# Decoder trunk on eight cores: own buffers for the last sample jobs, output weights in four pieces without a barrier, and another order in the last down projection

## The edit

It does four things. The last four jobs (92 to 95) get Kx and Vx buffers of their own in room that is free by then, loaded in unit 22. `w_o` is laid out in DRAM in four column blocks of 256, loaded as four transfers at the first four key sums of unit 23, and each is waited for by itself. The barrier is gone for TensorE, the projection's first four blocks ("wo", 0, 0 to 3) stand among the steps of unit 23, and the first piece of x for the residual comes in two halves. In the last down projection, piece 2 is three blocks ahead of piece 3 and its final norm and stores stand among piece 3's blocks; that projection has four weight buffers.

```diff
+def last_down_steps(s):
+    out, behind = [], []
+    pairs = [(2, 0), (2, 1), (2, 2)] + [x for f in range(5) for x in ((3, f), (2, f + 3))] + [(3, f) for f in range(5, KC)]
+    for p, f in pairs:
+        if p == 2:
+            out += [("dnT", 1, f)] + [("resT", 1)] * (f == KC - 1)
+        out.append(("dn", 1, p, f))
+        out += behind
+        behind = [("sum", s, p, f)]
+        if (p, f) == (3, 5):
+            out += [("rstd", s, 2), ("sumT", s), ("rstdT", s)] + [("y", 2, c) for c in range(4)] + [("yT",)]
+        elif (p, f) == (3, 6):
+            out += [("y", 2, c) for c in range(4, KC)]
+    return out, behind
...
-    order = [("x0",)] + order[:12] + [("x1",)] + order[12:] + [("woT",)]
+    order = order[:10] + [("x0",)] + order[10:24] + [("x1",)] + order[24:] + [("woT",)]
...
-            steps, left = down_steps(l, h, s)
+            steps, left = last_down_steps(s) if (l, h) == (1, 1) else down_steps(l, h, s)
...
-    order += left + [("sumT", "fin"), ("rstdT", "fin"), ("yT",)]
-    for p in (2, 3):
-        order += final_chunks(p)
-    return order
+    return order + left + final_chunks(3)
...
+    for f, after in ((0, ("V", 23, 6)), (1, ("S", 23, 8)), (2, ("F", 7, 3)), (3, ("F", 7, 4))):
+        ORDER.insert(ORDER.index(after) + 1, ("wo", 0, f))
...
+        def job_buffer(n):
+            return n % 2 if n < JOBS - 4 else 4 + n - (JOBS - 4) if n < JOBS - 2 else 2 + n % 2
...
+        def down_buffer(q):
+            return q % 2 if q < 24 else q % 4
...
             def wo(p, f):
+                if p == 0 and f % 2 == 0:
+                    pe.wait_ge(*wo_ld[f // 2].at(f // 2))
+                if f == 0:
+                    pe.wait_ge(*ot_done.at((7, p)))
                 ps = fill(("wo", p, f))
...
-            for w in attention_end():
-                pe.wait_ge(*w)
             for w in sc.drained(sc.holds[4]) + sc.drained(sc.holds[5]) + nd.drained(nd.holds[6]) + nd.drained(nd.holds[7]):
                 pe.wait_ge(*w)
             mm.numbers = [0, 1, 2, 3, 4]
-            pe.wait_ge(*wo_ld.at("wo"))
...
+            def residual(key, p, f, l, gj):
+                dve.wait_ge(*mm.full.at(key))
+                if key[0] == "wo" and f == 0:
+                    dve.wait_ge(*xr_ld[p].at("h0" if p == 0 else p))
+                elif key == ("wo", 0, 4):
+                    dve.wait_ge(*xr_ld[4].at("h1"))
...
             for step in DRAINS:
-                if step[0] == "rs":
+                if step[0] == "wo":
+                    residual(step, step[1], step[2], 0, 16)
+                elif step[0] == "rs":
...
             def load_keys(n):
...
-                if n >= 2:
+                if n >= JOBS - 2:
+                    pool.wait_ge(*mm.full.at(("v", 22, len(V_GROUPS[1]) - 1)))
+                elif n >= JOBS - 4:
+                    pool.wait_ge(*sc.full.at((22, 8)))
+                elif n >= 2:
                     pool.wait_ge(*sc.full.at(("xs", n - 2)))
-                pool.dma_start(out=Kx[n % 2][:], in_=ckT[n]).then_inc(*kx_ld[n % 2].tick(n))
+                pool.dma_start(out=Kx[job_buffer(n)][:], in_=ckT[n]).then_inc(*kx_ld[job_buffer(n)].tick(n))
...
-                            pool.dma_start(out=wo_sb[:], in_=w_o).then_inc(*wo_ld.tick("wo"))
+                    if step[1] == 23 and step[2] < 4:
+                        q = step[2]
+                        pool.dma_start(out=wo_sb[:, q, :, :], in_=w_o[q]).then_inc(*wo_ld[q].tick(q))
...
+                elif step == ("V", 22, 3):
+                    for n in (JOBS - 2, JOBS - 1):
+                        load_keys(n)
+                        load_values(n)
+                elif step == ("V", 22, 7):
+                    for n in (JOBS - 4, JOBS - 3):
+                        load_keys(n)
+                        load_values(n)
...
-                if q >= 2:
-                    pool.wait_ge(*down_used(q - 2))
-                pool.dma_start(out=wd[q % 2][:], in_=w_down[q // 16, q % 8]).then_inc(*wd_ld[q % 2].tick(q))
+                if q in (26, 27):
+                    pool.wait_ge(*quad_used(q + 16))
+                elif q >= 2:
+                    pool.wait_ge(*down_used(q - 2 if q < 26 else q - 4))
+                b = down_buffer(q)
+                pool.dma_start(out=wd[b][:], in_=w_down[q // 16, q % 8]).then_inc(*wd_ld[b].tick(q))
...
             sp.wait_ge(*mm.full.at(("v", 23, len(V_GROUPS[0]) - 1)))
-            sp.dma_start(out=xr[:, :, 0:512], in_=xT[:, :, 2048:2560]).then_inc(*xr_ld[0].tick(0))
+            sp.dma_start(out=xr[:, 0:4, 0:512], in_=xT[:, 0:4, 2048:2560]).then_inc(*xr_ld[0].tick("h0"))
+            sp.wait_ge(*nd.full.at((23, 2)))
+            sp.dma_start(out=xr[:, 4:8, 0:512], in_=xT[:, 4:8, 2048:2560]).then_inc(*xr_ld[4].tick("h1"))
...
-        w_o=np.asarray(inp["w_o"][0], f), w_gate=np.asarray(inp["w_gate"], f), w_up=np.asarray(inp["w_up"], f),
+        w_o=np.ascontiguousarray(np.asarray(inp["w_o"][0], f).reshape(8, 128, 4, 256).transpose(2, 1, 0, 3)), w_gate=np.asarray(inp["w_gate"], f), w_up=np.asarray(inp["w_up"], f),
```

More of the change, by code:

```diff
@@ L390, in emit @@
     eedge = din("eedge", [16, 32, 32])
-    w_o = din("w_o", [D, D]).rearrange("(s p) f -> p s f", p=128)
+    w_o = din("w_o", [4, 128, 8, 256])
     w_gate = din("w_gate", [2, D, FF])
@@ L461, in emit @@
     wq = [hi.alloc("wq0", [128, KC, 384], BF16)]
+    m_psb7 = hi.mark()
     psb.append(hi.alloc("psb7", [128, 2, 512], BF16))
@@ L507, in emit @@
     wst.append(hi.alloc("wst3", [128, KC, 512], BF16))
+    hi.off = hi.lo + KC * NCOL * 4
+    Kx += [hi.alloc(f"Kx{i}", [128, 4, 128], BF16) for i in (2, 3)]
+    Vx += [hi.alloc(f"Vx{i}", [128, 4, 128], BF16) for i in (2, 3)]
+    assert hi.off <= m_psb7
+    hi.off = m_psb7 + 2048
+    Kx += [hi.alloc(f"Kx{i}", [128, 4, 128], BF16) for i in (4, 5)]
+    Vx += [hi.alloc(f"Vx{i}", [128, 4, 128], BF16) for i in (4, 5)]
+    assert hi.off <= m_psb7 + 8192
     hi.off = m_vst1
@@ L514, in emit @@
     hi.off = m_hiB + 30016
-    wo_sb = hi.alloc("wo_sb", [128, 8, D], BF16)
+    wo_sb = hi.alloc("wo_sb", [128, 4, 8, 256], BF16)
     hi.release(m_hiB)
@@ L526, in emit @@
     wd = [hi.alloc(f"wd{i}", [128, NJ, 128], BF16) for i in range(2)]
+    m_gsb = hi.mark()
+    for i in range(2):
+        hi.off = m_w + 8192 * i
+        wd.append(hi.alloc(f"wd{2 + i}", [128, NJ, 128], BF16))
+    hi.off = m_gsb
     gsb = [hi.alloc(f"gsb{i}", [128, 512], F32) for i in range(2)]
@@ L699, in emit @@
         half_sum, p_sum = steps("half_sum"), steps("p_sum")
-        s_out, kx_ld, vx_ld = steps("s_out", 16), loads("kx_ld", 2), loads("vx_ld", 2)
+        s_out, kx_ld, vx_ld = steps("s_out", 16), loads("kx_ld", 6), loads("vx_ld", 6)
         sb_ld, smp_dve, smp_act = steps("sb_ld", 16), steps("smp_dve"), steps("smp_act")
-        wo_ld, xr_ld, xrT_ld = steps("wo_ld", 16), loads("xr_ld", 4), steps("xrT_ld", 16)
+        wo_ld, xr_ld, xrT_ld = loads("wo_ld", 4), loads("xr_ld", 5), steps("xrT_ld", 16)
         t_full, t_act, t_dve = steps("t_full"), steps("t_act"), steps("t_dve")
@@ L708, in emit @@
         eh_ld, eh_exp = steps("eh_ld", 16), steps("eh_exp")
-        wg_ld, wu_ld, wd_ld = loads("wg_ld", 2), loads("wu_ld", 2), loads("wd_ld", 2)
+        wg_ld, wu_ld, wd_ld = loads("wg_ld", 2), loads("wu_ld", 2), loads("wd_ld", 4)
         wdw_ld, ext_ld, ext_st, convT_st = steps("wdw_ld", 16), loads("ext_ld", 2), loads("ext_st", 2), steps("convT_st", 16)
@@ L921, in job_scores @@
                 pe.wait_ge(*mm.act.at(("s", v)))
-                pe.wait_ge(*kx_ld[n % 2].at(n))
+                pe.wait_ge(*kx_ld[job_buffer(n)].at(n))
                 for c in range(4):
-                    ins = pe.matmul(ps[:, c:c + 1], Kx[n % 2][:, c, :], qs_st[:, g * 8 + slot, b + c:b + c + 1], start=True, stop=True)
+                    ins = pe.matmul(ps[:, c:c + 1], Kx[job_buffer(n)][:, c, :], qs_st[:, g * 8 + slot, b + c:b + c + 1], start=True, stop=True)
                 ins.then_inc(*sc.full.tick(("xs", n)))
@@ L932, in job_values, with fill, wo @@
                 slot, g = units[v]
-                pe.wait_ge(*vx_ld[n % 2].at(n))
+                pe.wait_ge(*vx_ld[job_buffer(n)].at(n))
                 pe.wait_ge(*sc.act.at(("xs", n)))
                 for c in range(4):
-                    ins = pe.matmul(ps[:, c:c + 1], Vx[n % 2][:, c, :], pall[:, g * 8 + slot, b + c:b + c + 1], start=True, stop=True)
+                    ins = pe.matmul(ps[:, c:c + 1], Vx[job_buffer(n)][:, c, :], pall[:, g * 8 + slot, b + c:b + c + 1], start=True, stop=True)
                 ins.then_inc(*nd.full.tick(("xv", n)))
+            def fill(key):
+                ps = mm.take(key)
+                for w in mm.clear(key):
+                    pe.wait_ge(*w)
+                return ps
+            def wo(p, f):
+                if p == 0 and f % 2 == 0:
+                    pe.wait_ge(*wo_ld[f // 2].at(f // 2))
+                if f == 0:
+                    pe.wait_ge(*ot_done.at((7, p)))
+                ps = fill(("wo", p, f))
```

(41 more changed lines are left out.)

## What the kernel has to compute

```python
def trunk(x, c, attn_bufs, conv_bufs, ...):
    for i in range(2):
        sh1, sc1, g1, sh2, sc2, g2 = split(silu(c) @ w_mod[i] + b_mod[i])
        h = rms_norm(x, g_mix[i]) * (1 + sc1) + sh1
        if i == 0:
            # q, k, v = h @ w_qkv: 3 groups x 8 heads; windows 128, 512, 2048, dilations 1, 4, 16;
            # softmax weights over the groups by their log-sum-exp, then out = o @ w_o
            out, st = dilated_mixture(h, w_qkv[0], w_o[0], rel_bias, attn_bufs)
        else:
            out, st = conformer_conv(h, w_pw1, b_pw1, w_dw, b_dw, ln_g, ln_b, w_pw2, b_pw2, buf)
        x = x + g1 * out
        h = rms_norm(x, g_ffn[i]) * (1 + sc2) + sh2
        x = x + g2 * ((silu(h @ w_gate[i]) * (h @ w_up[i])) @ w_down[i])
    return rms_norm(x, g_final)
```

## Baseline

| | |
|---|---|
| median of 3 runs (lowest, highest) | 2407.7 us (2405.65, 2411.76) |
| profiled execution: time, span of its slowest core (core 2) | 2409.42 us, 2407.9 us |
| spans of the cores | 2380.2 to 2407.9 us |
| PE, ACT, DVE, POOL busy | 90%, 39%, 37%, 28% of the span |
| core 2, 980 to 1001: PE busy, granted clock | 20.38 of 21.00 us, 1.00 |
| core 2, 1001 to 1011 | 3.05 of 10.00 us, 0.71 |
| core 2, 1011 to 1030 | 3.02 of 19.00 us, 0.50; DMA 197 GB/s |
| core 2, 1030 to 1040 | 4.58 of 10.00 us, 0.50; DMA 207 GB/s |
| core 2, 1040 to 1060 | 18.16 of 20.00 us, 0.85 |
| core 2, 2307 to 2387 | 79.47 of 80.00 us, 1.00 |

### One profiled run, no edit

The page is one execution under the profiler, slowest core; times in us unless marked ns, Lnnn a source line. Parts: engine busy times, 40 slices in busy tenths (PEclk is TensorE's granted clock), DMA queues, the critical chain, the costliest instruction groups (busy, mean ns, idle before and its releaser), DMA issues.

```text
span 2407.9 us, 49824 instructions; the slowest of 8 cores (2380.2 to 2407.9 us)
## 1 busy us (share of the span) xinstructions
PE 2165.7 (90%) x18070; PEld 1268.0 (53%) x18299; DVE 890.7 (37%) x1493; ACT 934.6 (39%) x1945; POOL 664.3 (28%) x934
## 2 busy tenths in 40 slices
PE   1578998999999999779999999989779799999996
PEld 1346676767767777534444444446436344444443
DVE  1753333344453444444221222147348522112212
ACT  2643444444544444335221233146457533121211
POOL 2005464645344443510111211121143011121102
PEclk9989999999999999889999999999989899999998
DMA  9636887887444544561575355456595157536723
GB/s 183 180 84 96 139 135 137 132 146 129 77 97 83 101 74 94 105 142 39 70 108 80 49 72 78 68 88 119 84 154 106 30 71 102 81 52 99 119 56 107
DMA packets 281740, 238.88 MB, mean 99 GB/s; under 512 B 51488, under 2 KB 252704, under 8 KB 281504
## 3 DMA queue, kind: packets, MB, share of 16 engines
q0 software_dynamic: 191968, 151.39, 45.3%
q1 hardware_dynamic: 89536, 84.30, 12.0%
HBM read 345.45 MB, written 41.54 MB: 161 GB/s over the span
## 4 chain that ended last, share of the span: by engine, by line
PE 76%; DMA 7%; issue 5%; ACT 4%; DVE 4%; SPq 2%; POOL 2%; DVEq 0%; ACTq 0%; POOLq 0%
PE ps_b L1031 25%; PE ps_b L1054 13%; PE ps_b L848 10%; PE ps_b L814 8%; PE ps_b L799 6%; PE ps_b L1078 3%; PE ps_b L1098 2%; PE ps_b L870 2%; PE ps_b L896 2%; SPq L2153 1%; DMA Vx<-cv 1%; DMA koutT<-kst 1%; DMA Kx<-ckT 1%; ACT hF L1410 1%; PE ps_b L1130 1%
## 5 line engine op out<-in xcount | busy, mean ns | idle before, releaser
L1031 PE MATMUL ps_b<-hF,wg 128*128 128x512 bf16 x1366 | 328.3, 379 | 4.2 <-ACT hF L1410 1.7
L1031 PE MATMUL ps_b<-hF,wu 128*128 128x512 bf16 x1380 | 330.0, 379 | 1.5
L1054 PE MATMUL ps_b<-aT,wd 128*128 128x512 bf16 x1377 | 302.7, 379 | 1.8
L1755 DVE TENSOR_TENSOR aT<-gsb,ps_b 128x512 bf16<-128x512 f32 x176 | 121.0, 688 | 454.2 <-PE ps_b L1031 426.4
L848 PE MATMUL ps_b<-wq,hT 128*128 128x128 bf16 x4416 | 286.9, 223 | 0.5 <-ACT Vb L1266 0.4
L814 PE MATMUL ps_b<-hT,wq 128*128 128x512 bf16 (+2 forms) x1176 | 264.8, 367 | 9.2 <-DVE KT L1595 5.3
L848 PEld LDWEIGHTS ps_b<-wq,hT 128*128 128x128 bf16 x4416 | 271.0, 126 | 1.7 <-issue 0.9
L1615 DVE TENSOR_TENSOR Pb<-Pf,Eb 128x512 bf16<-128x512 f32 x192 | 135.8, 707 | 362.1 <-ACT Pf L1278 269.8
L1428 ACT ACTIVATE gsb<-ps_b 128x512 f32<-128x512 f32 x176 | 105.0, 597 | 373.1 <-PE ps_b L1031 373.0
L1031 PEld LDWEIGHTS ps_b<-hF,wu 128*128 128x128 bf16 x1408 | 137.7, 98 | 166.2
L1054 PEld LDWEIGHTS ps_b<-aT,wd 128*128 128x128 bf16 x1408 | 136.5, 98 | 162.1
(11 more groups left out here) (243 smaller groups left out, 2885.9 us busy)
## 6 DMA issues: line engine op xcount, KB each, us to landing
wst<-w_mod POOLq DMA_DIRECT2D x96, 256.0 KB, 7.4
wg<-w_gate POOLq DMA_DIRECT2D x44, 512.0 KB, 5.6
wu<-w_up POOLq DMA_DIRECT2D x44, 512.0 KB, 7.8
wd<-w_down POOLq DMA_DIRECT2D x32, 704.0 KB, 6.9
wq<-wqkv POOLq DMA_DIRECT2D x24, 768.0 KB, 10.4
Kx<-ckT POOLq DMA_DIRECT2D x96, 128.0 KB, 4.4
Vx<-cv POOLq DMA_DIRECT2D x96, 128.0 KB, 4.9
koutT<-kst SPq DMA_DIRECT2D x40, 256.0 KB, 3.1
```

Of the source, the lines that this page charges most:

```text
L1031: ins = pe.matmul(ps[:], wt[:, k, j % 2 * 128:j % 2 * 128 + 128], hcols(hF, p)[:, k, :], start=(k == 0), stop=(k == KC - 1))
L1054: ins = pe.matmul(ps[:], wd[q % 2][:, j, :], aT[:, j, p % 2 * 512:p % 2 * 512 + 512], start=(j == 0), stop=(j == NJ - 1))
L1755: dve.tensor_tensor(aT[:, j, p % 2 * 512:p % 2 * 512 + 512], gsb[GATE_I[step] % 2][:], mm.of(("up", l, j, p))[:], ALU.mult).then_inc(*mm.d ...
```

## Measured

Change in run time: -0.76%.

| | before | after |
|---|---|---|
| median time, 18 runs each, on the same chips | 2409.2 us | 2392.1 us |
| ratio, 95% interval | | 0.9924 (0.9904 to 0.9945) |
| profiled execution: time, span of its slowest core | 2409.42, 2407.9 us (core 2) | 2392.96, 2391.4 us (core 3) |
| spans of the cores | 2380.2 to 2407.9 us | 2371.4 to 2391.4 us |

The ratio is worth 0.0076 x 2409 = 18 us, from 13 to 23.

A forecast was written before the change was run, and what follows sets the result against it. The prediction took TensorE's in-order chain of unit 23, waiting for Kx, and the final multiplies to bound the two changed stretches: 14 + 7 - 5 = 16 us, plus 6 at the end, total 22: 2386 us, between 2376 and 2398.

The forecast's parts named there:

- The term of 14 us: End of attention, unit 23: TensorE's wait for a Kx transfer queued behind the output weight falls away, 14.0 us.
- the one of the projection: Output projection: four of 32 tiles run in idle time of unit 23's chain, worth 4 x 1.73 = 6.9 us.
- late transfers take 5 back: Unit 23: late output-weight pieces and residual pieces of x, wanted earlier from loaded queues, give back 5 us.
- The end: After the last down projection: eight final multiplies (5.3 us) run under it, table maybe loaded already: 6 us.
- The way to slower: Unit 23: in-order VectorE waiting for x, or TensorE for the first weight piece, holds its drains: 2415 us; slower 0.03.

## Afterwards

### Why the prediction was right, and where its steps missed

The forecast was 2386 us, a gain of 22: 14 us from the wait for Kx, 7 from four projection blocks inside the last attention unit, 5 given back by transfers, 6 from the end. Measured were a ratio of 0.9924 and 2392 us, inside the range; the two stretches that it named gave 11.6 + 5.0 = 16.6 us.

**The main cause of the gain is the transfer queue.** Before, the keys of a sample job were issued right behind the output weight and landed 21.1 us later, and TensorE, which goes through the last unit in order, stood 10.7 to 15.1 us on the eight cores for them. The load of the weight, issued at 1005.9, is this line of the transfers of core 2 before, 1000 to 1045 (KB, us from issue to landing):

```profile
wo_sb<-w_o POOLq DMA_DIRECT2D x1, 2048.0 KB, 23.0
```

So it landed at 1028.9 and the keys at 1029.6; on the eight cores the keys landed 0.6 to 2.5 us after the weight. Giving the last four jobs buffers of their own, and loading them ahead of the weight, shortened the stretch from the last projection matmul to the first gate matmul from 117.9 to 106.4 us by itself, and the time to 0.9957 of before. With the whole change the stretch is 106.3. The Trainium skill, page "DMA: Bandwidth & Descriptors", section "Two DMAs through the same engine are not ordered", says that within one queue of one DMA engine descriptors start in order. The runs here are in line with it: a key transfer of the same size has a median of 4.4 us from issue to landing over the whole kernel, and had 21.1 behind the weight.

**The term of 14 us was too large.** It was worth 11.5. The 14.0 us were read on one core, the slowest; over the eight cores that wait is 12.9 us in the mean, and with the buffers alone the last unit became 12.0 us shorter. Another 0.5 us is lost behind the unit, where the first projection block now waits about 3 us for the weight on four of the cores. TensorE still waits for keys in the unit, but with the buffers alone the unit took 28.2 or 28.3 us on every core, whether these waits were 2.4 or 5.9 us, so there they cost nothing.

**The term that failed is the one of the projection.** The forecast said that four blocks inside the last unit give 4 x 1.73 = 6.9 us while the chain of that unit stays as it is, and that late transfers take 5 back. The net, near 2, is close to the 0 measured, but that is luck: neither half is right.

To see it, divide at the seventh residual of the first piece (a residual is the VectorE step that adds a finished block to x, eight to a piece). The sample tokens' sums come behind it in every kernel. Means over the eight cores, in us:

| kernel | last projection matmul to seventh residual | seventh to sixteenth residual (the same on every core) |
|---|---|---|
| before | 58.6 | 23.9 |
| before, with the jobs' buffers | 47.1 | 23.9 |
| whole change, blocks put back behind the unit | 45.7 | 26.0 |
| whole change | 44.9 | 26.0 |
| whole change, sums ten steps earlier | 44.1 | 23.3 |

- The blocks themselves give 0.8 us (45.7 to 44.9, from one execution each). They stand in the in-order stream of TensorE ahead of the unit's own steps, at a granted clock of 0.69 over that stretch on core 2, and the first takes 3.21 us where 1.73 was counted (3.19 with the blocks put back behind the unit). The unit grows from 27.9 to 32.8 us, and eats almost all of the 5.8 us by which the first piece shrinks.
- The rest of the projection's part, that is no barrier for TensorE, the weight waited for piece by piece, x in two halves and a step of the sample tokens put later, gives 1.4 us (47.1 to 45.7). These were not tried apart.
- All of that is given back behind the seventh residual, 26.0 us instead of 23.9. The cause is not a transfer: in this stretch no TensorE or VectorE step waits for the weight or for x on any core. It is VectorE's order: the change moves the sample tokens' sums (nine operations, 4.1 us) from the end of the first piece into the middle of the second.

This is how the two orders look on VectorE. Before, core 2, timeline:

```profile
1057.85 0.75 DVE L1707 SCALAR_TENSOR_TENSOR xr<-ps_b,modT,xr 128x512 f32<-128x512 f32 x1 [1.19 <-PE ps_b L981]
1058.52 0.55 DVE L1685 TENSOR_TENSOR vs_st<-ks_st,vs_st 128x384 f32<-128x384 f32 x1
...
1062.36 0.29 DVE L1700 TENSOR_TENSOR OT<-num,den 128x128 bf16<-128x128 f32 x1
1062.57 2.06 DVE L1707 SCALAR_TENSOR_TENSOR xr<-ps_b,modT,xr 128x512 f32<-128x512 f32 x3
```

After, core 3, timeline; a TensorE line that waited stands among them:

```profile
1053.31 0.74 DVE L1699 SCALAR_TENSOR_TENSOR xr<-ps_b,modT,xr 128x512 f32<-128x512 f32 x1
...
1054.57 0.55 DVE L1738 TENSOR_TENSOR vs_st<-ks_st,vs_st 128x384 f32<-128x384 f32 x1
...
1058.62 0.68 DVE L1779 TENSOR_TENSOR tmp<-xr,rstd 128x512 f32<-128x512 f32 x1
...
1059.22 0.75 DVE L1699 SCALAR_TENSOR_TENSOR xr<-ps_b,modT,xr 128x512 f32<-128x512 f32 x1
...
1060.89 0.38 PE L1050 MATMUL ps_b<-sqr,ones_b 128*128 128x512 bf16 x1 [3.30 <-ACT sqr L1415]
...
1061.55 0.69 DVE L1779 TENSOR_TENSOR tmp<-xr,rstd 128x512 f32<-128x512 f32 x1 [1.59 <-ACT hF L1452]
...
1062.16 0.75 DVE L1699 SCALAR_TENSOR_TENSOR xr<-ps_b,modT,xr 128x512 f32<-128x512 f32 x1
```

Before, the sums fell where VectorE had only residuals to do. The eighth residual came 4.7 us after the seventh, where 1.9 us is usual, but three residuals, done back to back in 2.06 us, caught up. After, the sums fall among the norm of the first piece, where VectorE and ScalarE hand each block back and forth (the 1.59 us of idle time for hF is one such hand-over). That chain sets the pace: its residuals are 2.94 us apart (1059.22 to 1062.16), while TensorE brings a block every 1.95 us. The two residuals around the sums are 5.91 us apart (1053.31 to 1059.22). So of the 4.1 us, 3.0 are lost for good, and the other 1.1 fall into idle time that the hand-over leaves.

The second piece by itself, counted from the eighth residual, grew more, from 19.2 to 24.1 us. Of these 4.9 us only the 3.0 are the sums in the chain. The other 1.9 are a matter of where one counts from: before, the eighth residual was itself late, which lengthened the first piece and shortened the second. With the sums moved ten steps earlier, into plain residuals again, the second piece took 21.3 us, and the whole stretch from the last projection matmul to the first gate matmul 102.8 instead of 106.3. So placed, the projection's part does pay, by some 3 us against the 106.0 and 106.4 of the two kernels that have the jobs' buffers and not this part (one profiled execution each).

The strongest check is the kernel with the jobs' buffers and the new last down projection only, the output weight in one transfer and the barrier in place: ratio 0.9930 (0.9903 to 0.9957), against 0.9924 with everything. As it stands, the projection's part of the change adds nothing that can be measured; without the jobs' buffers, where it also breaks up the weight that stands in the queue, it gives 3.8 us.

**The end was forecast at 6 us and gave 5.0** (21.5 to 16.5 us; 21.5 to 16.4 with that part alone), less 0.4 us by which the last down projection itself got longer. Eight multiplies less are 5.3 us and the table load 1.28, 6.6 in all. What takes it back is again VectorE's order: the last down matmul ends at 2375.24, but its residual starts at 2377.25, behind four early multiplies of the other piece, where before it started 0.1 us after its matmul. The Trainium skill, page "ScalarE: Activation LUTs", section "What ACT_TABLE_LOAD costs", has about 1283 ns for the table load, and the traces agree with 1.28 us.

**The way to slower was a residual that waits for its x, or TensorE for the first weight piece, and so holds the last unit's own drains. It did not come**: on no core did VectorE wait for x, or TensorE for the weight, in the changed kernel. The last unit did get longer, from 27.9 to 32.8 us, but by the blocks' own work. The warning that VectorE works in order was right, in a place where the forecast did not look: one piece further on.

### What to carry to other kernels

A small load that the next step needs must be issued ahead of a large one on its queue; look in the chain of waits for a small transfer with a landing time far above its median, and at what was issued just before it. When steps of an in-order engine are moved to fill one gap, list what shares their new place: here 4.1 us of VectorE work were nearly free where the engine catches up afterwards, and cost 3.0 us where it sets the pace. Before two neighbouring stretches are compared, see whether the mark between them has moved itself: part of what the first piece seemed to gain and the second to lose was one late residual. And measure the parts of a combined change alone, as one of three here cancelled itself while the total still looked as forecast.

### What the runs showed of the hardware

In the second piece of the output projection the last residuals came 2.94 us apart on all eight cores and in every kernel, and the piece had the same length on every core to 0.1 us (19.2, 24.1 and 21.3 us), though TensorE's granted clock there was 1.00 on most cores and 0.86 on core 2 of the changed kernel. The last attention unit without the jobs' buffers, where TensorE waited for transfers, took 35.4 to 47.3 us on the cores of one execution. A spread among the cores is thus a hint that transfers bind a stretch. Its absence says only that they do not: the last down projection, where TensorE is busy all the time, is also the same on all (81.4 us), and so is the last attention unit with the buffers (28.2 to 28.3 us), though TensorE still waited 2.4 to 5.9 us for keys in it.
